# A hybrid decoder layer on 8 cores: the sum for the norm of x1 moved into the second up product, x1 turned behind the FFN and read in PSUM, value copies waited for one by one

## The chip, the cores and the metric

One Trainium2 chip, all 8 of its cores, one launch. Each core computes 128 of the 1024 tokens (and the two tokens ahead of them, which the convolution needs) and exchanges nothing with the others. The metric is the device time of the slowest core in microseconds, the median of the runs.

## The reference

One layer on x (1024 tokens, 1024 features), in float32:

```
h = rms_norm(x);  z = h @ w_in
y_ret = silu(g) * group_norm(retention(q, k, v))
y_mla = softmax(q_m k_m^T, causal) @ v_m
x1 = x + rms_norm(concat(y_ret, y_mla) @ w_o)

u = causal_conv3(rms_norm(x1) @ w_up)            # 2 x 2816 columns
x2 = x1 + rms_norm((gelu(u_gate) * u_up) @ w_down)

e = (p @ w_ple) * sigmoid(x2 @ w_ple_gate + b)
out = x2 + rms_norm(e)
```

Each `rms_norm` is `y * rsqrt(mean(y*y) + eps) * g`.

## The kernel before

The program is written out by hand: each of the five engines has one list of instructions, in the order of its function (`tensor_program`, `scalar_program`, `vector_program`, `pool_program`, `sync_program`), and semaphores are all that binds the lists together. No scheduler moves anything. A wait stops its engine's whole list. SyncE loads the weights as units of 128 x 1024 float32 (512 KB) through a ring of 15 slots: unit u is asked for when unit u - 15 has been used.

Layout: until the FFN's hidden activations, features lie on the partitions and the core's 130 tokens in the columns ("turned"); `m.x1` is x1 in this form, 8 blocks of 128 features. From the down projection on, tokens lie on the partitions and features in the columns ("rows"). So x1 is needed twice: turned, for the FFN's input, and in rows, for the sum x2 = x1 + norm(f). `turn_x1` makes rows of it with 8 transposes on TensorE (L1888).

A float32 product of TensorE shows as two records in the trace, a transpose as one. PSUM has 8 banks, `ps[:, b, :]`, each 512 float32 wide. Products that need speed are made of two halves (`float32r`, high and low part), in three passes: high x high, high x low, low x high; a weight's high part is copied by ScalarE (`part_hi`, L1016), its low part is a subtraction on VectorE (`part_lo`, L1422).

The order of the work around the change, with its lines:

1. **Value products and output projection.** TensorE makes the value products of four pairs of heads, one after the other, into banks 4 to 7 (L1855, semaphore `uv_done`). ScalarE copies pairs 0 and 2 to `m.mix` (L988), VectorE pairs 1 and 3 (L1374); all four add to one semaphore, `y_mla`. TensorE waits for its value 4, then runs the attention half of the output projection: 8 blocks of 4 products (`add_mix`, L1811); the other half was added earlier.
2. **First norm.** Squares, sum with a matrix of ones, root; VectorE, GpSimd and ScalarE make x1 and ScalarE its gained copy `m.h_own` (L1000). The norm of x1 itself is not applied to `h_own` but to the FFN's up products, so they can start before it is known.
3. **Front of the FFN.** Units come in the order gate 0, gate 1, up 0, up 1, gate 2, up 2, gate 3, up 3, down 0, gate 4, up 4, down 1, and so on, the down product three tiles behind (`FF_ORDER`). The first two go together (`project_two`, L1915), waiting for one block of `h_own` at a time. `project` (L1614) does one unit of 8 products. After up 0 stands `turn_x1` (to banks 4 and 5), after up 1 the sum over x1's squares, `sum_added` (L1608), whose operand VectorE reduces first (L1184, `x1_added`).
4. **Behind the sum.** `root` is ScalarE's part of the inverse root (L833, L835), `rstd` VectorE's refinement of it (L1168 to L1170), which ends in `m.norm`. ScalarE next copies the turned x1 from banks 4 and 5 to `m.x1_rows` (L1007), then loads the table for GELU with a tiny instruction (L1008). For each tile j, VectorE norms the up products (`norm_up`, L1418), ScalarE does the last tap of the convolution (`tap`, L1025), VectorE the other two (L1431), ScalarE the GELU (L1032), VectorE the product and its two halves (L1446 to L1449). `down(j)` on TensorE (L1901) waits for the low part of its weight and for these halves; `down(0)` also for `x1_rows`, since it writes banks 4 and 5.
5. **Behind the FFN.** TensorE puts the bias of the gate into banks 6 and 7 (L1953) and runs 4 products that nobody reads (`keep_warm`, L1620, into bank 0). ScalarE squares and sums f (L1044), GpSimd makes its inverse root (L757), VectorE adds x2 by blocks of 256 columns (`add_x2`, L1476). TensorE turns x2 (`turn_x2`, L1941, banks 0 and 1), ScalarE and VectorE split it (L1053, L1481), and the gate products follow (L1945).

## Time and profile before

| | us |
|---|---|
| median of 3 runs | 353.21 |
| lowest, next | 352.15, 353.21 |
| the profiled execution | 352.86 |
| its span, first to last instruction, slowest core (core 3) | 351.3 |
| the spans of the 8 cores | 348.3 to 351.3 |
| TensorE busy in the span | 336.6 (96%) |
| VectorE, ScalarE, GpSimd busy | 216.1, 157.0, 67.8 |

All times below are of core 3, counted from its first instruction. A row of the timeline gives start, duration, engine, line, what is written from what, and how many records are merged into the row; in brackets stand the idle time of the engine ahead of it and what ended that. The ends of TensorE's records are modelled and contain the time until the result has landed, so a row's duration is longer than the step from its start to the next row's.

### The profile page before, as it was taken

What the parts mean: (1) busy time and instruction counts of PE and PEld (TensorE: products, weight loads), DVE (VectorE), ACT (ScalarE), POOL (GpSimd) and SP (SyncE); (2) the same over time, 40 slices, a digit from 0 to 9 for tenths busy, and PEclk for the clock granted to TensorE, in tenths of its full rate; (3) what the DMA queues carried; (4) which work ended last, traced back from release to release, by engine and by line L of the source; (5) the groups of instructions that cost most, each with busy time, mean ns of one, the idle gap of its engine ahead of it and who ended that gap; (6) DMA issues with size and microseconds to landing.
All of it is one profiled execution on the core that took longest, in us unless ns stands there. A gap on an engine that the chain in (4) does not pass through costs nothing.

```text
span 351.3 us, 7374 instructions; the slowest of 8 cores (348.3 to 351.3 us)
## 1 busy us (share of the span) xinstructions
PE 336.6 (96%) x2394; PEld 306.2 (87%) x2394; DVE 216.1 (62%) x476; ACT 157.0 (45%) x328; POOL 67.8 (19%) x105
## 2 busy tenths in 40 slices
PE   6989999999999999999999999989999999999992
PEld 6878889899899999978888986989999999999692
DVE  0689896258233155777458135488877666886884
ACT  3475713424212142854456115455544343554663
POOL 2232566326144080022121100000000000000003
PEclk9899999999999999999999999999999999999998
DMA  6998499432100089990000059998999999996001
GB/s 158 305 323 305 150 339 312 163 119 74 49 2 0 2 247 315 327 371 18 0 3 1 2 177 299 343 352 253 311 325 323 315 313 319 336 305 230 2 1 60
DMA packets 20057, 68.92 MB, mean 196 GB/s; under 512 B 2226, under 2 KB 3634, under 8 KB 20020
## 3 DMA queue, kind: packets, MB, share of 16 engines
q1 hardware_dynamic: 19444, 67.58, 59.1%
q10 hardware_dynamic: 576, 0.87, 0.9%
q8 instruction: 20, 0.33, 0.4%
q14 instruction: 17, 0.14, 0.2%
HBM read 67.92 MB, written 0.52 MB: 195 GB/s over the span
## 4 chain that ended last, share of the span: by engine, by line
PE 81%; DMA 5%; DVE 4%; issue 3%; ACT 3%; SPq 2%; DVEq 0%; POOLq 0%; POOL 0%; ACTq 0%
PE banks L1614 25%; PE banks L1533 22%; PE banks L1901 9%; DMA w_raw<-in_w_kvl 5%; PE banks L1811 4%; PE banks L1800 3%; PE banks L1772 3%; PE banks L1945 3%; PE banks L1784 2%; PE banks L1915 1%; PE banks L1766 1%; PE banks L1590 1%; SPq L613 1%; SPq L619 1%; PE banks L1672 1%
## 5 line engine op out<-in xcount | busy, mean ns | idle before, releaser
L1614 PEld LDWEIGHTS banks<-h_own,unit_slot 128*128 128x128 f32 x832 | 96.8, 191 | 1.7
L1614 PE MATMUL banks<-h_own,unit_slot 128*128 128x130 f32 x832 | 97.6, 275 | 0.0
L1533 PE MATMUL banks<-w_kvl,x_part 128*128 128x336 f32 (+1 forms) x504 | 94.5, 347 | 2.8 <-ACT w_kvl L775 1.6
L1533 PEld LDWEIGHTS banks<-w_kvl,x_part 128*128 128x128 f32 x504 | 84.2, 191 | 11.8 <-issue 3.9
L1025 ACT ACTIVATE conv_acc<-up_normed,gains 128x128 f32<-128x128 f32 x44 | 19.3, 486 | 26.5 <-DVE up_normed L1418 26.3
L1901 PE MATMUL banks<-part,ffn_inner 128*128 128x512 f32 x88 | 27.8, 406 | 1.3 <-DVE part_rows L1422 1.3
L1143 DVE SCALAR_TENSOR_TENSOR rope_products<-banks,rstd_x,rope_cos 128x512 f32<-128x512 f32 x8 | 6.0, 750 | 32.8 <-PE banks L1533 32.4
L1431 DVE SCALAR_TENSOR_TENSOR conv_acc<-up_normed,gains,conv_acc 128x128 f32<-128x128 f32 x88 | 25.0, 347 | 1.4 <-ACT conv_acc L1025 1.4
L806 ACT ACTIVATE lat_raw<-banks,rstd_x 128x160 f32<-128x160 f32 x8 | 3.1, 392 | 49.6 <-PE banks L1533 49.6
L757 POOL TENSOR_TENSOR rstd_row<-total_row,neghalf 128x1 f32<-128x1 f32 x2 | 1.1, 551 | 113.6 <-DVE total_row L1465 113.6
L1084 DVE SCALAR_TENSOR_TENSOR w_kvl<-w_raw,w_kvl 128x592 fp32r<-128x592 f32 x16 | 14.6, 925 | 13.4 <-ACT w_kvl L775 13.4
L748 POOL TENSOR_SCALAR probs<-probs,inverse 128x1024 f32<-128x1024 f32 (+1 forms) x9 | 10.1, 1119 | 52.8 <-DVE inverse L1336 52.8
L1901 PEld LDWEIGHTS banks<-part,ffn_inner 128*128 128x128 f32 x88 | 15.9, 188 | 4.1 <-issue 1.5
L1016 ACT ACTIVATE part<-unit_slot 128x1024 fp32r<-128x1024 f32 x18 | 18.6, 1042 | 0.0
L1032 ACT ACTIVATE gelu<-conv_acc 128x128 f32<-128x128 f32 x22 | 6.8, 310 | 22.7 <-DVE conv_acc L1431 22.7
L1901 PE MATMUL banks<-part_rows,ffn_inner 128*128 128x512 f32 x44 | 16.2, 408 | 0.0
L1811 PE MATMUL banks<-mix,unit_slot 128*128 128x130 f32 x128 | 15.3, 276 | 0.7 <-DVE mix L1374 0.7
L1422 DVE TENSOR_TENSOR part<-unit_slot,part 128x1024 fp32r<-128x1024 f32 x13 | 15.8, 1218 | 0.2 <-issue 0.2
L1343 DVE TENSOR_TENSOR probs_T<-banks,probs_T 128x512 fp32r<-128x512 f32 x16 | 10.3, 685 | 9.0 <-ACT probs_T L952 9.0
L1418 DVE TENSOR_TENSOR up_normed<-banks,norm_own 128x260 f32<-128x260 f32 x22 | 9.4, 426 | 10.3 <-PE banks L1614 10.1
L1811 PEld LDWEIGHTS banks<-mix,unit_slot 128*128 128x128 f32 x128 | 14.7, 191 | 0.9 <-issue 0.9
L1422 DVE TENSOR_TENSOR part<-unit_slot,part_rows 128x1024 fp32r<-128x1024 f32 x12 | 14.5, 1217 | 0.1
(236 smaller groups left out, 554.8 us busy)
## 6 DMA issues: line engine op xcount, KB each, us to landing
unit_slot<-in_units SPq DMA_DIRECT2D x98, 512.0 KB, 7.5
w_raw<-in_w_kvl SPq DMA_DIRECT2D x7, 596.0 KB, 13.5
x_row<-in_x_rows SPq DMA_DIRECT2D x8, 512.0 KB, 7.2
x_raw<-in_x_turned SPq DMA_DIRECT2D x6, 512.0 KB, 5.6
row_gains<-in_row_gains SPq DMA_DIRECT2D x2, 512.0 KB
mask_raw<-in_masks SPq DMA_DIRECT2D x1, 640.0 KB, 6.7
consts<-in_consts SPq DMA_DIRECT2D x1, 582.0 KB, 9.9
x_own<-in_x_own SPq DMA_DIRECT2D x1, 520.0 KB, 8.8
```

Source lines behind the costliest of these rows:

```text
L1016: act.activation(m.parts[0][i % PARTS], m.slots[u % RING], ACT.Copy).then_inc(s.part_hi, 1)
L1025: act.activation(m.acc[:, j % 2, i, :], m.up[:, j % 2, i, HALO:OWN], ACT.Identity, scale=m.gains[:, C_TAP2 + c:C_TAP2 + c + 1], bias=m.gai ...
L1084: dve.scalar_tensor_tensor(m.w[1][:, k, cols], m.w_raw[:, k, cols], m.w_in[:, k, 0:1], m.w[0][:, k, cols].bitcast(F32), ALU.mult, ALU.subt ...
L1422: dve.tensor_tensor(m.parts[1][i % PARTS], m.slots[MOVING[i] % RING], m.parts[0][i % PARTS].bitcast(F32), ALU.subtract).then_inc(s.part_lo, 1)
L1431: return dve.scalar_tensor_tensor(acc, z[:, i, HALO - back:OWN - back], m.gains[:, tap + c:tap + c + 1], acc, ALU.mult, ALU.add)
L1533: last = pe.matmul(out, m.x[xi][t][:, k, :], m.w[wi][:, k, a:b], start=(k == 0 and xi + wi == 0), stop=(k == KD - 1 and (xi, wi) == end))
L1614: last = pe.matmul(out, w[:, k, :], acts[:, k, :], start=(k == 0), stop=(k == KD - 1))
L1772: last = pe.matmul(out, lat[a], m.lat_T[b][:, cols], start=False, stop=(a == 1))
L1800: last = pe.matmul(ps[:, 6, 0:width], m.lat_parts[a][:, t, :], m.all_T[b][:, t, 0:width], start=(t == 0 and a + b == 0), stop=(t == TILES ...
L1811: return pe.matmul(ps[:, MIX_BANKS[b // 2], (b % 2) * OWN:(b % 2 + 1) * OWN], w[:, k * P:(k + 1) * P], m.mix[:, k, :], start=(k == 0 and b ...
L1901: last = pe.matmul(ps[:, 4 + c, :], m.f[a][:, j % F_SLOTS, :], column_half(m.parts[b][j % PARTS], c), start=(j == 0 and a + b == 0), stop= ...
L1945: return pe.matmul(gate_bank(ps, q), m.x2_T[a][:, k, :], column_block(m.parts[b][(FF_TILES + k) % PARTS], q), start=False, stop=(k == KD - ...
```

## The change

1. The four value copies add to two semaphores, `y_even` (ScalarE's) and `y_odd` (VectorE's). TensorE no longer waits for all of them ahead of the output projection; in the first block, each of the four products waits for its own copy.
2. `project` can run something in its middle; up 1 is called so that the sum for the norm of x1 stands between its fourth and its fifth product.
3. `turn_x1` leaves the place behind up 0 and goes behind the bias products, where it replaces the four products that nobody reads. It writes banks 0 and 1. ScalarE's two copies of it, their semaphore and the buffer `x1_rows` are gone (the buffer shared its place with `out_rows`, so no other buffer moves), and so is the wait of `down(0)` for them.
4. `add_x2` reads x1 in PSUM, by `x1_rows(ps, i)`, and waits at each block for the half that it reads. The turned x2 goes to banks 4 and 5 instead of 0 and 1.

```diff
+def x1_rows(ps, i):
+
+    return ps[:, i // 2, (i % 2) * COLS:(i % 2 + 1) * COLS]
...
     for pair in range(0, PAIRS, 2):
         act.wait_ge(s.uv_done, pair + 1)
-        act.activation(m.mix[:, PAIRS + pair, :], ps[:, 4 + pair, 0:OWN], ACT.Copy).then_inc(s.y_mla, 1)
+        act.activation(m.mix[:, PAIRS + pair, :], ps[:, 4 + pair, 0:OWN], ACT.Copy).then_inc(s.y_even, 1)
...
     root(ps[:, 7, 0:OWN], s.x1_sum, 4, D_MODEL)
-    for c in range(2):
-        act.wait_ge(s.x1_turned, c + 1)
-        act.activation(column_half(m.x1_rows, c), ps[:, 4 + c, :], ACT.Copy).then_inc(s.x1_rows, 1)
     own(act.activation(m.lat_junk[:, 0:1], m.ones[:, 0:1], ACT.Gelu_apprx_tanh))
...
-        dve.tensor_copy(m.mix[:, PAIRS + pair, :], ps[:, 4 + pair, 0:OWN]).then_inc(s.y_mla, 1)
+        dve.tensor_copy(m.mix[:, PAIRS + pair, :], ps[:, 4 + pair, 0:OWN]).then_inc(s.y_odd, 1)
...
-    dve.wait_ge(s.x1_rows, 2)
     def add_x2(i):
-        dve.scalar_tensor_tensor(column_block(m.x2, i), column_block(m.f_gained, i), m.rstd_row[:, 0:1], column_block(m.x1_rows, i), ALU.mult,
+
+        dve.wait_ge(s.x1_turned, i // 2 + 1)
+        dve.scalar_tensor_tensor(column_block(m.x2, i), column_block(m.f_gained, i), m.rstd_row[:, 0:1], x1_rows(ps, i), ALU.mult,
                                  ALU.add).then_inc(s.x2_ready, 1)
...
-    def project(u, out, acts):
+    def project(u, out, acts, between=None):
 
         w = take(u).rearrange("p (k c) -> p k c", k=KD)
         for k in range(KD):
+            if between and k == KD // 2:
+                between()
...
-    pe.wait_ge(s.y_mla, PAIRS)
     for b in range(KD):
         for k in range(PAIRS, KD):
+            if b == 0:
+                pe.wait_ge((s.y_even, s.y_odd)[k % 2], (k - PAIRS) // 2 + 1)
             last = add_mix(b, k)
...
-                last = pe.transpose(ps[:, 4 + c, i * P:(i + 1) * P], m.x1[:, 4 * c + i, HALO:OWN], m.ident)
+                last = pe.transpose(ps[:, c, i * P:(i + 1) * P], m.x1[:, 4 * c + i, HALO:OWN], m.ident)
...
-        if j == 0:
-            pe.wait_ge(s.x1_rows, 2)
...
-            project(U_FF + i, ps[:, (0, 1, 6, 7)[j % 4], z * OWN:(z + 1) * OWN], m.h_own)
-        if (kind, j) == ("up", 0):
-            turn_x1()
-        if (kind, j) == ("up", 1):
-            sum_added(s.x1_added, s.x1_sum)
+            out = ps[:, (0, 1, 6, 7)[j % 4], z * OWN:(z + 1) * OWN]
+            if (kind, j) == ("up", 1):
+                project(U_FF + i, out, m.h_own, lambda: sum_added(s.x1_added, s.x1_sum))
+            else:
+                project(U_FF + i, out, m.h_own)
...
-            last = pe.transpose(ps[:, i % 2, k * P:(k + 1) * P], m.x2[:, (2 * i + k) * P:(2 * i + k + 1) * P], m.ident)
+            last = pe.transpose(ps[:, 4 + i % 2, k * P:(k + 1) * P], m.x2[:, (2 * i + k) * P:(2 * i + k + 1) * P], m.ident)
...
-    keep_warm(F_WAIT, bank=0)
+    turn_x1()
```

What the engines are given, in order, at the three places. TensorE at the output projection, before (`o_lat` are the attention's results, `mix` the copies, `unit_slot` a weight unit; a row's waits stand in brackets):

```order
L1855 MATMUL banks<-o_lat,unit_slot_60 64x130 [waits x_first_in10,av_copied]
L1855 MATMUL banks<-o_lat,unit_slot_60 64x130 x7
L1811 MATMUL banks<-mix,unit_slot_61 128x130 [waits y_mla,x_first_in11]
L1811 MATMUL banks<-mix,unit_slot_61 128x130 [waits x_first_in11] x3
L1811 MATMUL banks<-mix,unit_slot 128x130 [waits unit_in0] x4
```

and now:

```order
L1855 MATMUL banks<-o_lat,unit_slot_60 64x130 [waits x_first_in10,av_copied]
L1855 MATMUL banks<-o_lat,unit_slot_60 64x130 x7
L1811 MATMUL banks<-mix,unit_slot_61 128x130 [waits y_even,x_first_in11]
L1811 MATMUL banks<-mix,unit_slot_61 128x130 [waits y_odd,x_first_in11]
L1811 MATMUL banks<-mix,unit_slot_61 128x130 [waits y_even,x_first_in11]
L1811 MATMUL banks<-mix,unit_slot_61 128x130 [waits y_odd,x_first_in11]
L1811 MATMUL banks<-mix,unit_slot 128x130 [waits unit_in0] x4
```

The one wait for all copies has become four, one at each product of the first block; the blocks behind it are as they were.

TensorE at the front of the FFN, before, from the second row of up 0 on (`x_112` is x1, `consts` holds the identity, slot 59 has up 1, slot 60 gate 2):

```order
L1614 MATMUL banks<-h_own,unit_slot_58 128x130 x7
L1888 MATMUL banks<-consts,x_112 128x128 x8
L1614 MATMUL banks<-h_own,unit_slot_59 128x130 [waits x_first_in02]
L1614 MATMUL banks<-h_own,unit_slot_59 128x130 x7
L1608 MATMUL banks<-root_own,ones 128x130 [waits x1_added]
L1614 MATMUL banks<-h_own,unit_slot_60 128x130 [waits x_first_in10]
```

and now:

```order
L1614 MATMUL banks<-h_own,unit_slot_58 128x130 x7
L1614 MATMUL banks<-h_own,unit_slot_59 128x130 [waits x_first_in02]
L1614 MATMUL banks<-h_own,unit_slot_59 128x130 x3
L1606 MATMUL banks<-root_own,ones 128x130 [waits x1_added]
L1614 MATMUL banks<-h_own,unit_slot_59 128x130 x4
L1614 MATMUL banks<-h_own,unit_slot_60 128x130 [waits x_first_in10]
```

The eight turns are gone from here, and the sum with `ones` stands four products into up 1. ScalarE in the same place, before and then now (`x_rows` is the buffer `x1_rows`):

```order
L833 ACTIVATE root_own<-banks,eps 128x130 [waits x1_sum]
L835 ACTIVATE norm_own<-root_own 128x130 [waits root_ready]
L1007 ACTIVATE x_rows<-banks 128x512 [waits x1_turned] x2
L1008 ACTIVATE lat_junk<-ones 128x1
L1025 ACTIVATE conv_acc<-up_normed,gains 128x128 [waits act_own,up_normed]
L1032 ACTIVATE gelu<-conv_acc 128x128 [waits conv_read]
```

```order
L833 ACTIVATE root_own<-banks,eps 128x130 [waits x1_sum]
L835 ACTIVATE norm_own<-root_own 128x130 [waits root_ready]
L1005 ACTIVATE lat_junk<-ones 128x1
L1022 ACTIVATE conv_acc<-up_normed,gains 128x128 [waits act_own,up_normed]
L1029 ACTIVATE gelu<-conv_acc 128x128 [waits conv_read]
```

Its two copies are gone, so the table load (ahead of `lat_junk`) follows the root directly. TensorE behind the FFN, before (`x_129` is x2):

```order
L1953 MATMUL banks<-bias_rows,ones 128x512 [waits row_gains_in,up_normed]
L1953 MATMUL banks<-bias_rows,ones 128x512
L1620 MATMUL banks<-ones 128x128 x4
L1941 MATMUL banks<-consts,x_129 128x128 [waits x2_ready]
L1941 MATMUL banks<-consts,x_129 128x128
...
L1945 MATMUL banks<-part_116,x_T_132 128x256 [waits part_hi,x2_hi]
```

and now (`x_112` is x1, `x_128` x2):

```order
L1950 MATMUL banks<-bias_rows,ones 128x512 [waits row_gains_in,up_normed]
L1950 MATMUL banks<-bias_rows,ones 128x512
L1887 MATMUL banks<-consts,x_112 128x128 x8
L1938 MATMUL banks<-consts,x_128 128x128 [waits x2_ready]
L1938 MATMUL banks<-consts,x_128 128x128
...
L1942 MATMUL banks<-part_115,x_T_131 128x256 [waits part_hi,x2_hi]
```

The turns of x1 stand where the four products with `ones` stood, ahead of the turns of x2.

## Rows read from the trace of the kernel before

**Rows 1.** Waits of TensorE, 200 to 345 us (waiter <- releaser: us, times, longest)
```profile
PE banks L1901 <- DVE part_rows L1422: 1.3, 1, 1.3
PE banks L1811 <- DVE mix L1374: 0.7, 1, 0.7
```
**Rows 2.** Timeline at the value copies (start, us, engine, line, work)
```profile
201.72 1.11 PE L1855 MATMUL banks<-o_lat,unit_slot 128*64 128x130 f32 x16
203.50 7.40 PE L1811 MATMUL banks<-mix,unit_slot 128*128 128x130 f32 x64 [0.67 <-DVE mix L1374]
...
202.26 0.28 ACT L988 ACTIVATE mix<-banks 128x130 f32<-128x130 f32 x1 [0.68 <-PE banks L1855]
...
202.95 0.29 DVE L1374 COPY mix<-banks 128x130 f32<-128x130 f32 x1 [0.17 <-PE banks L1855]
```
**Rows 3.** Timeline of TensorE at the front of the FFN
```profile
215.87 4.14 PE L1915 MATMUL banks<-h_own,unit_slot 128*128 128x130 f32 x32 [0.21 <-ACT h_own L1000]
...
221.64 1.04 PE L1888 MATMUL banks<-consts,x 128*128 128x128 f32 x8
222.51 1.96 PE L1614 MATMUL banks<-h_own,unit_slot 128*128 128x130 f32 x16
224.31 0.39 PE L1608 MATMUL banks<-root_own,ones 128*128 128x130 f32 x2
...
233.17 0.47 PE L1901 MATMUL banks<-part,ffn_inner 128*128 128x512 f32 x1 [1.31 <-DVE part_rows L1422]
...
234.65 3.74 PE L1614 MATMUL banks<-h_own,unit_slot 128*128 128x130 f32 x32
...
239.62 3.74 PE L1614 MATMUL banks<-h_own,unit_slot 128*128 128x130 f32 x32
```
**Rows 4.** Timeline of ScalarE and of VectorE in the same stretch
```profile
225.25 0.31 ACT L835 ACTIVATE norm_own<-root_own 128x130 f32<-128x130 f32 x1
225.47 1.07 ACT L1007 ACTIVATE x_rows<-banks 128x512 f32<-128x512 f32 x2
226.56 1.28 ACT L1008 ACT_TABLE_LOAD   x1
...
228.20 0.88 ACT L1025 ACTIVATE conv_acc<-up_normed,gains 128x128 f32<-128x128 f32 x2
...
220.01 2.06 DVE L1184 TENSOR_REDUCE root_own<-squares 128x130 f32<-128x1040 f32 x1 [2.14 <-ACT squares L1003]
...
227.00 0.43 DVE L1418 TENSOR_TENSOR up_normed<-banks,norm_own 128x260 f32<-128x260 f32 x1 [0.17 <-DVE norm_own L1170]
...
231.59 1.22 DVE L1422 TENSOR_TENSOR part_rows<-unit_slot,part 128x1024 fp32r<-128x1024 f32 x1
```
**Rows 5.** Timeline of TensorE and of VectorE behind the FFN
```profile
328.43 1.13 PE L1953 MATMUL banks<-bias_rows,ones 1*128 1x512 f32 x4
329.49 1.16 PE L1620 MATMUL banks<-ones 128*128 128x128 f32 x8
...
332.13 3.08 PE L1945 MATMUL banks<-part,x_T 128*128 128x256 f32 x24 [0.23 <-ACT x_T L1053]
...
330.47 1.27 DVE L1476 SCALAR_TENSOR_TENSOR x<-ffn_gained,rstd_row,x_rows 128x256 f32<-128x256 f32 x3 [0.27 <-POOL rstd_row L757]
...
343.69 0.42 DVE L1500 TENSOR_TENSOR ple_e<-banks,ple_sigmoid 128x256 f32<-128x256 f32 x1 [0.29 <-ACT ple_sigmoid L1061]
...
346.02 0.42 DVE L1505 TENSOR_TENSOR ple_gained<-ple_e,row_gains 128x256 f32<-128x256 f32 x1 [0.17 <-DVE rest_row L1503]
```
**Rows 6.** Window 225:230 (us; busy of PE, PEld, DVE, ACT, POOL; PEclk; DMA share; GB/s)
```profile
225.00:230.00 5.00, 5.00 (x47) 5.00 (x46) 2.77 (x9) 3.91 (x9) 0.00 (x0) 1.00 1.00 359
```
**Rows 7.** TensorE's first weight products, and the windows behind them
```profile
8.38 3.96 PE L1533 MATMUL banks<-w_kvl,x_part 128*128 128x512 f32 x12 [1.61 <-ACT w_kvl L775]
...
10.00:11.00 1.00, 1.00 (x5) 0.90 (x4) 0.86 (x2) 0.00 (x0) 0.00 (x0) 0.50 1.00 314
...
13.00:14.00 1.00, 1.00 (x6) 0.94 (x5) 1.00 (x2) 0.23 (x1) 0.94 (x1) 0.81 1.04 298
```

More of the change, by code:

```diff
@@ L38 @@
 WARM_UP = 12
-X1_WAIT = 0
-F_WAIT = 4
 POOL_X1 = (2,)
@@ L386, in place @@
     m.x1 = cols("x1", KD)
-    first = taken[0]
-    m.x1_rows = late("x1_rows", D_MODEL)
-    at_start(first)
     m.out = late("out_rows", D_MODEL)
@@ L496, in place @@
     s.uv_done = sem("uv_done")
-    s.y_mla = sem("y_mla")
+    s.y_even = sem("y_even")
+    s.y_odd = sem("y_odd")
     s.mix_sq = sem("mix_sq")
@@ L509, in place @@
     s.x1_turned = sem("x1_turned")
-    s.x1_rows = sem("x1_rows")
     s.row_gains_in = sem("row_gains_in")
@@ L1052, in scalar_program @@
         act.wait_ge(s.x2_turned, i + 1)
-        act.activation(quarter(m.x2_T[0], i), ps[:, i % 2, 0:COLS].rearrange("p (k n) -> p k n", k=2), ACT.Copy).then_inc(s.x2_hi, 1)
+        act.activation(quarter(m.x2_T[0], i), ps[:, 4 + i % 2, 0:COLS].rearrange("p (k n) -> p k n", k=2), ACT.Copy).then_inc(s.x2_hi, 1)
     for i in range(FF_TILES + 6, FF_TILES + KD):
@@ L1480, in x2_lo @@
         dve.wait_ge(s.x2_hi, i + 1)
-        dve.tensor_tensor(quarter(m.x2_T[1], i), ps[:, i % 2, 0:COLS].rearrange("p (k n) -> p k n", k=2),
+        dve.tensor_tensor(quarter(m.x2_T[1], i), ps[:, 4 + i % 2, 0:COLS].rearrange("p (k n) -> p k n", k=2),
                           quarter(m.x2_T[0], i).bitcast(F32), ALU.subtract).then_inc(s.x2_lo, 1)
@@ L1880, in tensor_program @@
         last.then_inc(s.unit_done, 1)
-    keep_warm(X1_WAIT)
     def turn_x1():
```

## The prediction

> **What bounds the kernel now.** I read the waits of TensorE behind 200 us first [rows 1]. The reader is to see how few there are: the longest is 1.3 us, ahead of the first product with a down-projection weight, the next 0.7 us, ahead of the attention half of the output projection. TensorE is the engine on the path from there to the last norm. So an edit here is worth the TensorE time that it takes out, or a wait that it shortens, and nothing else.
>
> The timeline of the value copies [rows 2] shows the second wait from inside. The value products end at 202.83 (201.72 + 1.11). Four copies out of PSUM follow them, ScalarE's first at 202.26 and VectorE's last at 202.95 to 203.24, and the 32 products with them begin at 203.50, 0.67 after TensorE fell idle.
>
> The timeline at the front of the FFN [rows 3] shows the first. Behind up 0, TensorE runs the eight turns of x1 (0.87 from start to start, 221.64 to 222.51), up 1 (1.80), and only then the sum for the norm, at 224.31. The engines behind it [rows 4] then need until 232.81 to have the low part of the first down weight ready: norm, table load, tap, convolution, GELU, the split of the weight. TensorE takes it up at 233.17, after 1.31 us of nothing, so it was free at 231.86.
>
> Behind the FFN [rows 5] TensorE waits whatever it does: two bias products, four fillers (eight records), and then x2 has to come from ScalarE, GpSimd and VectorE, the first add at 330.47.
>
> **The change part by part, on the clock of the profiled core.**
>
> *Value copies waited for one by one.* The output block that comes first has four products, each of which now waits for its own copy. The fourth is the only one that needs the last copy, and it can't begin before 203.50. Before, it began three products later, 203.50 + 3 x 0.23 = 204.19 (7.40 / 32 = 0.23 each). That is a gain of 0.69 at most. The first product can begin when the copy of 202.26 + 0.28 = 202.54 has come in; with the 0.26 that passed between the last copy's end and TensorE's start, at 202.80, when TensorE still has the value products until 202.83. Three products from there end at 203.52, so the upper bound is 0.67. What the three extra waits cost, no row shows alone. The nearest is the first FFN pair, which waits at each of eight features: 32 records in 4.14, against 32 in 3.74 where nothing waits [rows 3]. That is 0.40 over seven waits, 0.06 each, 0.17 for three. Both ends: 0.50 to 0.67 by these rows, and 0 if a stopped weight load costs each step as much as it saves. I take 0.55. Behind each waiting product stand all the later ones of the output projection, in order, and behind those both norms; that is why the term counts in full.
>
> *Turns of x1 out of the front.* Eight records fewer on TensorE ahead of the first down product: 0.87. They return behind the FFN, in the place of the eight filler records, which took 1.16 with TensorE waiting anyway. Started at 329.49, with 0.87 for all eight and about 0.2 until the last has landed, the second half is readable at 330.5; the first add needs only the first half (330.1) and begins at 330.47, the third add needs the second half and begins two adds later. Cost nothing, hidden by the wait for the x2 chain; if it weren't, 0.4 at most (the half turned last).
>
> *Sum for the norm inside up 1.* It moves ahead of the turns and of half of up 1, from 224.31 to 221.64 + 0.90 = 222.54, which is 1.77 earlier. It needs VectorE's reduction, which ends at 220.01 + 2.06 = 222.07 [rows 4], so 0.47 are to spare. If that cover were gone, TensorE would stand in the middle of up 1 for the difference, with the whole FFN queued behind it.
>
> *Copies of x1 gone from ScalarE.* They lie between the root of the norm and the table load. Before, VectorE norms up 0 at 227.00 to 227.43, but the first tap begins at 228.20, because ScalarE has copies (1.07) and table (1.28) first. After: the root chain ends at 225.56 - 1.77 = 223.79, table and what follows it take 228.20 - 226.56 = 1.64, so ScalarE is free at 225.43. VectorE norms up 0 at 225.23 to 225.66; with 0.12 between the engines (the last value product's end to the last copy's start [rows 2]) the tap begins at 225.78. That is 2.42 earlier, and what is late next is VectorE's norm, not ScalarE.
>
> *What this gives at the first down product.* From the tap on the chain is the same work, so the split weight ends at 232.81 - 2.42 = 230.39, and a product could begin at 230.75 (0.36 later, as before). TensorE is free at 231.86 - 0.87 = 230.99. The chain wins by 0.24, so the 1.31 of waiting goes whole, and TensorE is late next. Bounds: 1.31 at best; if the sum gained only the 0.87 of the turns, the product could begin at 233.17 - 0.87 - 0.65 = 231.65 (0.65 from the tap), and 0.65 of the 1.31 would go.
>
> The wait of the first down product for the row copies goes too, but they were long done (226.54). The later rounds repeat every 4.97 with no wait over the 1.3 and 0.7 of [rows 1], so the lead stays. Transfers run at up to 359 GB/s in this stretch [rows 6]; a round (234.65 to 239.62 in [rows 3], 4.97) takes three units of 524,288 bytes, 316 GB/s, and the ring asks for each unit 15 units ahead of its use, so TensorE's 2.7 us of lead don't run into them.
>
> *x1 read from PSUM in the last adds.* SBUF adds of this kind take 1.27 for three [rows 5]. One from PSUM isn't in the trace; the nearest pair is VectorE's product of 256 columns out of PSUM, 0.42, and out of SBUF alone, 0.42. One such add lies on the path; the two behind it now carry a wait of their own, and behind them VectorE's low parts of x2 and of the gate weights are queued, for which TensorE waits. Bounds 0 (by that pair) to 0.15 (a third of an add, 1.27 / 3 = 0.42), I take 0.06. The Trainium skill (Perfetto Trace Analysis, Optimizing Scalar/DVE Operations) says against this change that a VectorE instruction pays about 125 ns of access to PSUM and 60 ns to SBUF; by it the term would be 0.07. The equal 0.42 of the pair doesn't show that difference.
>
> Sum: 0.55 + 0.87 + 1.31 - 0.06 = 2.67. The profiled execution took 352.86 (span 351.3), so 350.2. The three runs shown have a median of 353.21, of which the lowest two (352.15, 353.21) lie around the profiled one, so I give its number unmoved.
>
> **The rivals.**
>
> *The clock falls behind the FFN.* TensorE's granted clock was at the lower level (0.50, 1.2 GHz) from 10.00 us on and came back within 13.00 to 14.00 (at 13.38, by the mean of 0.81), 3.4 us in all, after the engine had stood idle for 1.61 ahead of 8.38 [rows 7]. Behind the FFN it now has turns where it had products, between the biases' end (329.49) and the first gate product (332.13): 2.64 with turns and idle time alone. If turns don't hold the clock, a core loses half of 3.4, 1.7: 350.2 + 1.7 = 351.9. For it: the fall at the start needed less idle time. Against it: turns stream through the array as products do, and the eight in the front (with products all round) were followed by the full clock: the row of 225 to 230 has 1.00 [rows 6]. The Trainium skill (TensorE: Matmul & The Clock Gate, part 4) says that a transpose doesn't count as busy for this clock in the way a product does, which is this rival; No row here has turns alone, so the trace neither agrees nor disagrees.
>
> *The sum gains less.* If TensorE's sum is released late, or ScalarE's table load is the end of the chain, the first down product still waits: 0.65 of the 1.31 stays (the bound above), and the copies give 0.3: 350.2 + 0.66 + 0.25 = 351.1. For it: the margin of 0.24 is small. Against it: every duration in the chain is from rows.
>
> *The lead is given back.* Something behind (a late unit, the x2 chain) takes all but the value copies' gain: 352.3. Against it: rate and depth of the ring above. This is also the case in which the change does next to nothing.
>
> *Slower.* One mechanism, the clock again, at the same place: it falls at 332.13 and doesn't return while the gate products run, which are 96 records of 0.12 (24 took 3.08), 11.7 us in all. At half speed they take 11.7 longer: 361.9. It decides from a stretch of 5.3 us at the lower level on, since half of that is the whole gain. Against it: the products are dense, and dense products brought the clock back after 3.4 us at the start.
>
> **How the numbers follow.** Forecast 350.2: 0.59, own range 349.4 to 350.9. Clock fall of one stretch 351.9: 0.19. Less gained 351.1: 0.14. Given back 352.3: 0.03. Slower, 361.9: 0.03. Something unseen to the good, a stage that I think bound by another engine running over 2% of the kernel faster: 0.02. The range 349.2 to 352.1 holds the first three and runs' own spread of a few tenths. Two per cent, about what a measurement of this kernel can tell from no change, is 7.1 us, and the whole gain is 2.7, or 0.8%. So faster by over 2%: 0.02, within 0.95, slower by over 2% 0.03.
>
> **What would show it.** Value copies: the gap ahead of the output products falls from 0.67 to about 0.1, with small gaps inside the first four. Front: the sum stands between two halves of up 1, with no wait for the reduction; the table load follows the root at once; TensorE has no wait, or one under 0.3, at the first down product, which begins 2.7 us earlier (2.2 against the start of up 0). Behind: the turns end before the first add, the clock stays 1.00 until the last gate product. Wrong would be: a wait at the reduction, a wait over 0.3 at the first down product, a clock of 0.5 anywhere between 327 and 345, or a first add that waits for the turns.

## The result, and the profile after

The changed kernel took 348.85 us (median of 5 runs, 348.58 to 349.42); the kernel before, run beside it, 352.93. In some executions of any of these kernels the cores of one die show a lower granted clock and the time is several per cent longer (here one of the five of the kernel before, 398.23; the other four have a median of 352.59), and the ratios, and all medians from here on, leave such executions out. The ratio is 0.9895, with a 95% interval of 0.9879 to 0.9911: about 3.7 us less. The profiled execution took 349.42, against 352.86 before, 3.44 less. The forecast was 350.2, that is 2.67 less, so the kernel gained 0.77 more than the sum of its terms. The head of the page after:

```profile
span 347.9 us, 7359 instructions; the slowest of 8 cores (346.1 to 347.9 us)
PE 335.6 (96%) x2386; PEld 305.8 (88%) x2386; DVE 215.3 (62%) x476; ACT 155.9 (45%) x326; POOL 68.7 (20%) x105
```

TensorE is busy for the same share of a span that is 3.4 shorter. The slowest core is now core 2, before it was core 3, but both start the value products at 201.72, so from there on their clocks can be laid side by side. The waits of TensorE from 200 to 345 us (waiter <- releaser: us, times, longest):

```profile
PE banks L1938 <- DVE x L1474: 0.5, 1, 0.5
PE banks L1942 <- ACT x_T L1050: 0.2, 1, 0.2
PE banks L1912 <- ACT h_own L1000: 0.2, 1, 0.2
```

Both waits of [rows 1] are gone. What is left was there before too. The timeline of the changed kernel, beside [rows 2]:

```profile
201.72 1.11 PE L1855 MATMUL banks<-o_lat,unit_slot 128*64 128x130 f32 x16
202.26 0.28 ACT L988 ACTIVATE mix<-banks 128x130 f32<-128x130 f32 x1 [0.68 <-PE banks L1855]
...
202.84 4.40 PE L1811 MATMUL banks<-mix,unit_slot 128*128 128x130 f32 x37
...
202.96 0.29 DVE L1371 COPY mix<-banks 128x130 f32<-128x130 f32 x1 [0.17 <-PE banks L1855]
```

The output products begin at 202.84 instead of 203.50, while VectorE's last copy still runs, to 203.25. At the front of the FFN, beside [rows 3] and [rows 4]:

```profile
215.23 4.14 PE L1912 MATMUL banks<-h_own,unit_slot 128*128 128x130 f32 x32 [0.21 <-ACT h_own L1000]
219.21 2.85 PE L1614 MATMUL banks<-h_own,unit_slot 128*128 128x130 f32 x24
221.90 0.39 PE L1606 MATMUL banks<-root_own,ones 128*128 128x130 f32 x2
222.12 8.22 PE L1614 MATMUL banks<-h_own,unit_slot 128*128 128x130 f32 x72
230.10 0.48 PE L1898 MATMUL banks<-part,ffn_inner 128*128 128x512 f32 x1
...
219.36 2.05 DVE L1181 TENSOR_REDUCE root_own<-squares 128x130 f32<-128x1040 f32 x1 [2.14 <-ACT squares L1003]
...
223.17 1.28 ACT L1005 ACT_TABLE_LOAD   x1
...
225.11 0.88 ACT L1022 ACTIVATE conv_acc<-up_normed,gains 128x128 f32<-128x128 f32 x2 [0.44 <-DVE up_normed L1415]
...
228.51 1.21 DVE L1419 TENSOR_TENSOR part_rows<-unit_slot,part 128x1024 fp32r<-128x1024 f32 x1
```

The sum stands inside up 1 with no wait (the reduction ended at 221.41, 0.49 ahead), the table load follows the root, and the first down product starts with no idle time in front of it. Behind the FFN, beside [rows 5]:

```profile
325.36 1.13 PE L1950 MATMUL banks<-bias_rows,ones 1*128 1x512 f32 x4
...
326.42 1.09 PE L1887 MATMUL banks<-consts,x 128*128 128x128 f32 x8
...
327.41 1.26 DVE L1474 SCALAR_TENSOR_TENSOR x<-ffn_gained,rstd_row,banks 128x256 f32<-128x256 f32 x3 [0.27 <-POOL rstd_row L757]
...
328.04 0.80 PE L1938 MATMUL banks<-consts,x 128*128 128x128 f32 x4 [0.52 <-DVE x L1474]
...
329.07 3.09 PE L1942 MATMUL banks<-part,x_T 128*128 128x256 f32 x24 [0.23 <-ACT x_T L1050]
```

The turns end at 327.51, just behind the start of the first add, which waits for GpSimd's root and not for them (its half was turned by then). The three adds from PSUM take 1.26, as those from SBUF did (1.27). The windows of TensorE behind the FFN (columns as in [rows 6]) show no fall of the clock:

```profile
326.00:328.00 2.00, 1.52 (x12) 0.86 (x8) 1.71 (x5) 1.16 (x3) 0.56 (x1) 1.00 0.00 0
328.00:330.00 2.00, 1.74 (x12) 1.37 (x13) 1.65 (x4) 1.45 (x3) 0.00 (x0) 1.00 0.00 0
```

Stage by stage on the two slowest cores, each length from start to start:

| stage | before | after | gain | forecast |
|---|---|---|---|---|
| value products to the first FFN product | 14.15 | 13.51 | 0.64 | 0.55 |
| first FFN product to the sum for the norm | 8.44 | 6.67 | 1.77 | 1.77 |
| sum to the first down product | 8.86 | 8.20 | 0.66 | 0.41 |
| first down product to the first add | 97.30 | 97.31 | -0.01 | 0 |
| first add to the first gate product | 1.66 | 1.66 | 0 | -0.06 |
| first gate product to the end of the last | 12.55 | 12.20 | 0.35 | 0 |

They sum to 3.41 of the 3.4 in the span. The last row is one that no step of the prediction had. It shows in the chain of work that ended last. Before:

```profile
337.08 4.61 PE banks L1945 x39
341.69 0.12 issue
341.81 1.32 PE banks L1945 x9
```

and after:

```profile
334.01 5.70 PE banks L1942 x48
```

Before, TensorE had to stop for the low part of the last gate weight: it ended at 341.66 (340.44 + 1.22, below), and the next weight load of TensorE (engine PEld) began behind it, with 0.29 idle ahead:

```profile
341.78 0.53 PEld L1945 LDWEIGHTS banks<-part,x_T 128*128 128x128 f32 x4 [0.29 <-issue]
```

Going back from there along VectorE, an instruction that is late in the kernel before is the third low part of x2:

```profile
335.53 0.38 ACT L1053 ACTIVATE x_T<-banks 128x256 fp32r<-128x256 f32 x1 [1.24 <-PE banks L1941]
...
336.37 0.42 DVE L1481 TENSOR_TENSOR x_T<-banks,x_T 128x256 fp32r<-128x256 f32 x1 [0.85 <-ACT x_T L1053]
...
340.44 1.22 DVE L1422 TENSOR_TENSOR part<-unit_slot,part 128x1024 fp32r<-128x1024 f32 x1
```

Its high part ended at 335.91, and it began 0.46 later. In the changed kernel the same pair stands 0.10 apart (332.85 to 332.95):

```profile
332.47 0.38 ACT L1050 ACTIVATE x_T<-banks 128x256 fp32r<-128x256 f32 x1 [1.25 <-PE banks L1938]
...
332.95 0.43 DVE L1479 TENSOR_TENSOR x_T<-banks,x_T 128x256 fp32r<-128x256 f32 x1 [0.51 <-ACT x_T L1050]
```

All eight cores of either kernel agree with these stages to some hundredths, except that the first is up to 0.09 longer on the other cores of the kernel before. So the trace left four questions: is the first row of the table the value copies alone; where do the 0.25 at the first down product come from; what is the 0.36 on VectorE (0.46 less 0.10); and did the turns hold the clock, or would it have held anyway? The experiments take them in turn. In the first two groups of runs the kernel before had medians of 352.13 (`y_alone`, `x2_banks`, `three_waits`, `one_wait`) and 352.21 (`sum_behind`, `copies_back`, `turns_twice`, `no_fill`).

### The profile page after: what moved, and what is told of

Its sections match the earlier page's. It is cut to its first block, busy times and chain, and to the rows that moved or that the text cites. A ratio compares the mean times of both kernels' runs of the same rounds, so it can differ in the third digit from the quotient of the medians.

```text
span 347.9 us, 7359 instructions; the slowest of 8 cores (346.1 to 347.9 us)
## 1 busy us (share of the span) xinstructions
PE 335.6 (96%) x2386; PEld 305.8 (88%) x2386; DVE 215.3 (62%) x476; ACT 155.9 (45%) x326; POOL 68.7 (20%) x105
## 4 chain that ended last, share of the span: by engine, by line
PE 92%; DVE 3%; DMA 2%; ACT 1%; issue 1%; DVEq 0%; POOLq 0%; POOL 0%; SPq 0%; ACTq 0%
PE banks L1531 31%; PE banks L1614 27%; PE banks L1898 9%; PE banks L1811 4%; PE banks L1800 3%; PE banks L1772 3%; PE banks L1942 3%; PE banks L1784 2%; DMA x_second<-in_x_turned 2%; PE banks L1912 1%; PE banks L1766 1%; PE banks L1588 1%; PE banks L1672 1%; PE banks L1692 1%; PE banks L1713 1%
## 5 line engine op out<-in xcount | busy, mean ns | idle before, releaser
L1531 PEld LDWEIGHTS banks<-w_kvl,x_part 128*128 128x128 f32 x504 | 85.2, 193 | 11.7 <-issue 3.8
L1081 DVE SCALAR_TENSOR_TENSOR w_kvl<-w_raw,w_kvl 128x592 fp32r<-128x592 f32 x16 | 14.6, 924 | 11.4 <-ACT w_kvl L775 11.3
```

Of the source, the lines that this page charges most:

```text
L1081: dve.scalar_tensor_tensor(m.w[1][:, k, cols], m.w_raw[:, k, cols], m.w_in[:, k, 0:1], m.w[0][:, k, cols].bitcast(F32), ALU.mult, ALU.subt ...
L1531: last = pe.matmul(out, m.x[xi][t][:, k, :], m.w[wi][:, k, a:b], start=(k == 0 and xi + wi == 0), stop=(k == KD - 1 and (xi, wi) == end))
```

## Experiments

### The value copies alone

`y_alone` is the kernel before with part 1 of the change (the copies add to the two semaphores as there; the diff shows TensorE's side):

```diff
-    pe.wait_ge(s.y_mla, PAIRS)
     for b in range(KD):
         for k in range(PAIRS, KD):
+            if b == 0:
+                pe.wait_ge((s.y_even, s.y_odd)[k % 2], (k - PAIRS) // 2 + 1)
```

> The kernel before with the four value copies on two semaphores and waited for one by one, nothing else. Theory A (the wait is worth the step by which the output products begin earlier): they begin within 0.03 us of the value products' modelled end instead of 0.67 later, the 64 records take 7.40 to 7.45, and everything behind is 0.64 us earlier; time about 352.0 against 352.6. Rival (the waits stop TensorE's weight loads): the 64 records take 7.6 or more and under 0.5 is gained.

It took 351.38, a ratio of 0.9975 (0.9961 to 0.9988), 0.9 us less by the ratio (0.4 to 1.4). The timeline of TensorE:

```profile
200.34 1.11 PE L1856 MATMUL banks<-o_lat,unit_slot 128*64 128x130 f32 x16
201.46 7.42 PE L1812 MATMUL banks<-mix,unit_slot 128*128 128x130 f32 x64
```

The gap is gone: 1.12 from value products to output products, where it was 1.78 to 1.87 on the eight cores before. The 64 records took 7.42 instead of 7.40, so the three extra waits cost 0.02, not the 0.17 of the neighbouring row that I had taken as a bound. From the value products to the first FFN product it is 13.50 to 13.52 on all eight cores, where it was 14.15 on the profiled core of the kernel before and 14.19 on most others: the part is worth 0.64 to 0.68, about its upper bound of 0.67.

### VectorE's late low part: banks, waits, place

Three things differ close to that instruction between the two kernels: the bank that x2 is turned into, the waits ahead of the adds, and where the instructions stand in VectorE's list. (A fourth, that the adds read x1 from PSUM, is answered by `three_waits` and `one_wait` below.) `x2_banks` is the kernel before with the turned x2 in banks 4 and 5; what reads it on ScalarE and VectorE follows:

```diff
-            last = pe.transpose(ps[:, i % 2, k * P:(k + 1) * P], m.x2[:, (2 * i + k) * P:(2 * i + k + 1) * P], m.ident)
+            last = pe.transpose(ps[:, 4 + i % 2, k * P:(k + 1) * P], m.x2[:, (2 * i + k) * P:(2 * i + k + 1) * P], m.ident)
```

> The kernel before with the turned x2 in banks 4 and 5 instead of 0 and 1, nothing else. In the kernel before, VectorE's third low part of x2 begins 0.46 us after ScalarE's high part has ended, in the changed kernel 0.10 after it, and the gate products are 0.35 shorter there. Theory B (a bank is what it waits for): here the third low part begins 0.10 after the high part and the gate products take 0.35 us less, time 352.3. Theory C (its place in VectorE's list of instructions, which three new waits have moved): nothing changes, 0.46 stays.

`three_waits` is the kernel before with a wait, long fulfilled, ahead of the second, third and fourth add. That gives VectorE the same number of waits as in the changed kernel (one taken out, four put in):

```diff
     def add_x2(i):
+        if i:
+            dve.wait_ge(s.x1_rows, 2)
```

> The kernel before with a wait that is long fulfilled (for the row copies of x1) ahead of each of the second to fourth add of x2, so that VectorE's list has three instructions more ahead of the third low part of x2, as in the changed kernel. Theory C (place in the list): the third low part of x2 begins about 0.10 us after ScalarE's high part instead of 0.46, and the last gate products no longer wait 0.1 to 0.35 for VectorE's last weight part; 0.35 us earlier at the end, time 352.3. Theory B (bank): 0.46 and the time stay.

`one_wait` is the changed kernel with a single wait for both halves of the turned x1, which brings the number back to that of before:

```diff
-        dve.wait_ge(s.x1_turned, i // 2 + 1)
+        if i == 0:
+            dve.wait_ge(s.x1_turned, 2)
```

> The changed kernel with one wait for both halves of the turned x1 ahead of the first add of x2, none ahead of the others: three instructions fewer in VectorE's list. Theory C: the stall comes back, the third low part of x2 begins about 0.46 us after ScalarE's high part and the end is 0.35 us later, time about 349.2 against 348.9. Theory B: no stall; only the first add may begin up to 0.1 later, since it now waits for the second half of the turns.

`x2_banks` took 352.21, ratio 0.9997 (0.9986 to 1.0008): no difference. ScalarE's and VectorE's rows of its slowest core:

```profile
335.43 0.39 ACT L1053 ACTIVATE x_T<-banks 128x256 fp32r<-128x256 f32 x1 [1.25 <-PE banks L1941]
336.29 0.42 DVE L1481 TENSOR_TENSOR x_T<-banks,x_T 128x256 fp32r<-128x256 f32 x1 [0.88 <-ACT x_T L1053]
```

The low part still starts 0.47 after the high part ends. The banks have nothing to do with it. `three_waits` took 351.69, ratio 0.9986 (0.9974 to 0.9997), and in its rows the delay is 0.11:

```profile
334.12 0.38 ACT L1053 ACTIVATE x_T<-banks 128x256 fp32r<-128x256 f32 x1 [1.25 <-PE banks L1943]
334.61 0.42 DVE L1483 TENSOR_TENSOR x_T<-banks,x_T 128x256 fp32r<-128x256 f32 x1 [0.51 <-ACT x_T L1053]
```

Its gate products took 12.18 to 12.22 on the eight cores. A kernel became faster by three waits that wait for nothing. `one_wait` took 349.40, ratio 0.9921 (0.9898 to 0.9944). By time it can't be told from the changed kernel, whose interval it overlaps. By its rows it can: the delay of 0.46 was back, with the adds still reading from PSUM, and with gate products of 12.54 to 12.57 on seven cores, and the first add came 0.22 later, as it now waited for the second half too. On the eighth core, core 0, the gate products took 13.84; its rows are below, with the clock.

Do the waits have to stand at the adds? `early_waits` puts the same three far ahead, in the FFN, into the kernel before:

```diff
     for j in range(FF_TILES):
+        if j in (5, 6, 7):
+            dve.wait_ge(s.x1_rows, 2)
         norm_up(j)
```

> The kernel before with three fulfilled waits (for the row copies of x1) in VectorE's list, one each ahead of the norms of up 5, 6 and 7, some 90 us before the place of the stall; the adds of x2 are untouched. The run with three such waits at the adds took the 0.46 us between ScalarE's third high part of x2 and VectorE's low part down to 0.10, and the gate products from 12.55 to 12.21. Theory C (the place in the list counts, by the number of instructions ahead): the same here, 0.10 and 12.21, though the waits stand far off. Rival D (the waits next to the adds change how VectorE runs them): 0.46 and 12.55 stay.

This and the last two experiments ran on another chip. There TensorE's granted clock was 0.81 to 0.82 in the FFN (240 to 320 us) on all cores of the three kernels traced, and the kernel before, which was not traced there, took 374.18. So only lengths behind the FFN, where the clock was 1.00 again, can be compared with those above. `early_waits` took 373.62, ratio 0.9953 (0.9904 to 1.0003), unresolved by time. Its rows:

```profile
357.07 0.38 ACT L1053 ACTIVATE x_T<-banks 128x256 fp32r<-128x256 f32 x1 [1.26 <-PE banks L1943]
357.56 0.42 DVE L1483 TENSOR_TENSOR x_T<-banks,x_T 128x256 fp32r<-128x256 f32 x1 [0.51 <-ACT x_T L1053]
```

0.10 to 0.11 again, and gate products of 12.20 to 12.22 on all eight cores. That speaks against what the waits do at the adds, and against the spacing of the adds. But the run has no counterpart: no kernel without the three waits was traced on this chip, so that the delay would have been there without them is assumed from the other chips. Over all runs of this study the delay is 0.45 to 0.48 on all eight cores of five kernels (before, `y_alone`, `x2_banks`, `one_wait`, `no_fill`), whose lists have no wait more than before ahead of that instruction, and 0.09 to 0.11 on all eight cores of the eight others, whose lists have three more. Such a wait is an instruction of its own: the pages count 7374 instructions for the kernel before and 7377 for `three_waits`, 7359 for the changed kernel and 7356 for `one_wait`. So the delay comes and goes with three waits more or less ahead in the list. That it is the place in the list, and not something else about a wait, is the reading that fits best; other numbers than three, and instructions other than waits, were not tried. Why the place would matter (fetching the list is what comes to mind) no run shows.

### The front: which end is late

`sum_behind` is the changed kernel with the sum behind up 1 again:

```diff
-                project(U_FF + i, out, m.h_own, lambda: sum_added(s.x1_added, s.x1_sum))
+                project(U_FF + i, out, m.h_own)
+                sum_added(s.x1_added, s.x1_sum)
```

> The changed kernel with the sum for the norm of x1 behind up 1 again (turns and copies stay out of the front). The sum begins 0.90 us later. In the changed kernel the low part of the first down weight ends 0.37 before the first down product begins, and a released product needs 0.36: by that the margin is only 0.01 to 0.05 us. Theory A: nearly all of the 0.90 shows as a wait ahead of the first down product, time 0.8 to 0.9 later, 349.7. Rival (the sum's place is hidden behind the other edits): under 0.3 later.

`copies_back` is the changed kernel with ScalarE's two copies back between root and table load (what they copy is not used), and with the first down product's wait for them; the buffer and the semaphore are back too:

```diff
     root(ps[:, 7, 0:OWN], s.x1_sum, 4, D_MODEL)
+    for c in range(2):
+        act.activation(column_half(m.x1_rows, c), ps[:, 4 + c, :], ACT.Copy).then_inc(s.x1_rows, 1)
...
         pe.wait_ge(s.f_hi, j + 1)
+        if j == 0:
+            pe.wait_ge(s.x1_rows, 2)
```

> The changed kernel with ScalarE's two copies of 512 columns out of banks 4 and 5 put back between the root and the table load (what they copy is not used) and the first down product's wait for them. Table load 1.07 us later, ScalarE free at 225.8 instead of 224.7, the first tap at about 225.8 instead of 225.1: 0.65 to 0.7 later, and as much of wait ahead of the first down product, time 0.65 later. Rival (ScalarE has slack here): under 0.2.

`turns_twice` is the changed kernel with eight more turns behind up 1, into banks 4 and 5, which nobody reads (`turn_x1` is given the first bank, and that its semaphore stays as it is):

```diff
                 project(U_FF + i, out, m.h_own, lambda: sum_added(s.x1_added, s.x1_sum))
+                turn_x1(4, False)
```

> The changed kernel with eight more turns of x1 (into banks 4 and 5, not read) behind up 1 in the front of the FFN, so that only TensorE's own work grows. Theory A (TensorE is what the first down product waits for): the first down product begins 0.87 us later and the time is 0.87 longer. Rival (the split of the weight is late anyway): less than 0.5, since the turns fill a wait.

Against the same runs of the kernel before: `sum_behind` 349.37, ratio 0.9915 (0.9894 to 0.9936); `copies_back` 349.57, 0.9923 (0.9902 to 0.9944); `turns_twice` 349.51, 0.9916 (0.9899 to 0.9933). Each gives back some 0.7 to 1 us of the change, but their intervals overlap each other's and that of the changed kernel (up to 0.9911), so the stages decide. TensorE and VectorE in `sum_behind`:

```profile
221.89 7.33 PE L1614 MATMUL banks<-h_own,unit_slot 128*128 128x130 f32 x64
229.75 0.47 PE L1898 MATMUL banks<-part,ffn_inner 128*128 128x512 f32 x1 [0.53 <-DVE part_rows L1419]
...
228.28 1.22 DVE L1419 TENSOR_TENSOR part_rows<-unit_slot,part 128x1024 fp32r<-128x1024 f32 x1
```

in `copies_back`:

```profile
229.49 0.48 PE L1906 MATMUL banks<-part,ffn_inner 128*128 128x512 f32 x1 [0.42 <-DVE part_rows L1425]
...
227.91 1.22 DVE L1425 TENSOR_TENSOR part_rows<-unit_slot,part 128x1024 fp32r<-128x1024 f32 x1
```

and in `turns_twice`:

```profile
222.10 1.04 PE L1887 MATMUL banks<-consts,x 128*128 128x128 f32 x8
...
230.06 0.48 PE L1899 MATMUL banks<-part,ffn_inner 128*128 128x512 f32 x1
```

With the sum 0.89 later, the down product comes 0.78 later and waits; with the copies back, the stage from sum to down product goes from 8.20 to 8.87 and it waits; with the turns doubled it comes 0.88 later and does not wait. So in the changed kernel TensorE is late, and the chain over ScalarE and VectorE is ahead of it by only 0.89 - 0.78 = 0.11. The ends are nearly tied: any one of the three edits undone costs 0.7 to 0.9 by itself, and the next edit of this kind would have to shorten both.

One thing in these rows was not forecast. The released product starts 0.25 after the low part has ended in `sum_behind` (229.50 to 229.75; 0.25 or 0.26 on all eight cores), but 0.36 after it in `copies_back` (229.13 to 229.49) and in the kernel before. Those two have one more fulfilled wait ahead of the product, the one for the row copies; `sum_behind` and the changed kernel don't. So a fulfilled wait seems to cost 0.11 here, right behind a wait that has just been released, and the whole margin of 0.11 would come from its removal. No run takes it out alone.

The rows also say where 0.25 of the forecast was lost. In `sum_behind` the product starts 0.78 later than it did, yet the idle time printed is 0.53: 0.25 less. Idle time is counted from the modelled end of the row ahead, 221.89 + 7.33 = 229.22; a product with nothing to wait for starts before that end. In the kernel before the 32 records of 234.65 end at 238.39 by the model [rows 3], and the next row starts at 238.15, 0.24 earlier:

```profile
238.15 1.63 PE L1901 MATMUL banks<-part,ffn_inner 128*128 128x512 f32 x6
```

### Did the turns hold the clock

`no_fill` is the kernel before without the four products that nobody reads (`F_WAIT` is how many):

```diff
-F_WAIT = 4
+F_WAIT = 0
```

> The kernel before without the four products that nobody reads behind the FFN, so that TensorE is idle from the end of the bias products to the first turn of x2, about 1.6 us. If idle time there can bring the clock down, some core shows a granted clock under 1.00 in the gate products, and its end is up to 1.7 us later. Then the changed kernel, which has turns in this place and a clock of 1.00 on all cores, shows that turns hold the clock. If the clock stays at 1.00 on all cores here too, neither the fillers nor the turns matter for it, and the time is that of the kernel before (352.6) to 0.2.

It has only two comparable executions (353.71 and 354.24), so it has no ratio. Its profile answers. Core 1, the slowest, in front of the gate products:

```profile
330.08 1.08 PE L1941 MATMUL banks<-consts,x 128*128 128x128 f32 x4 [1.54 <-DVE x L1476]
331.37 5.26 PE L1945 MATMUL banks<-part,x_T 128*128 128x256 f32 x24 [0.20 <-ACT x_T L1053]
```

and a window of core 4:

```profile
332.00:334.00 2.00, 2.00 (x11) 2.00 (x11) 2.00 (x4) 0.82 (x1) 0.00 (x0) 0.50 0.03 8
```

After 1.54 to 1.55 idle, the clock fell to its lower level (0.50) on seven of eight cores, and their gate products took 14.06 to 14.82 instead of 12.55: 1.5 to 2.3 us, a price in the order of the rival's 1.7. So the stretch is one where the clock can fall, and something has to stand in it. The changed kernel has only turns there. Its eight cores stayed at 1.00, and so did all 24 of `sum_behind`, `copies_back` and `turns_twice`, which ran on the same chip as `no_fill`. The stretch without products is no shorter in them: from the end of the biases to the first gate product it is 2.57 to 2.58, and in `no_fill` 2.58 to 2.59 on five of the seven cores that fell. In `one_wait` the idle time ahead of the turns of x2 was 0.73 instead of 0.52 on all eight cores, and one of them fell, core 0:

```profile
326.40 0.96 PE L1939 MATMUL banks<-consts,x 128*128 128x128 f32 x4 [0.73 <-DVE x L1475]
327.44 4.38 PE L1943 MATMUL banks<-part,x_T 128*128 128x256 f32 x24
```

```profile
327.00:328.00 1.00, 0.93 (x4) 0.60 (x3) 0.64 (x3) 0.83 (x3) 0.00 (x0) 0.50 0.00 0
```

Is it the turns, or would the changed kernel hold without them? `turns_early` moves them ahead of the last down product, so that the gap is empty; `fill_two` puts two products between the halves of the turns. First `turns_early`:

```diff
+            if j == FF_TILES - 1:
+                pe.wait_ge(s.up_normed, FF_TILES)
+                turn_x1()
             down(j)
...
     add_bias(1)
-    turn_x1()
```

> The changed kernel with the turns of x1 ahead of the last down product, so that nothing but idle time (about 1.6 us) stands between the bias products and the first turn of x2. The turns are then on the path: 0.87 us longer. Theory E (turns hold the clock in the changed kernel): without them in the gap most cores fall to 0.50 in the gate products, which take 1.5 us longer or more, as in the kernel before without its fillers (12.55 to 14.07 on most cores); in all 2.4 us longer. Rival F (the clock would have held anyway in the changed kernel): 0.87 longer and 1.00 on all cores.

and `fill_two`:

```diff
+                if c and i == 0:
+                    keep_warm(2, bank=1)
                 last = pe.transpose(ps[:, c, i * P:(i + 1) * P], m.x1[:, 4 * c + i, HALO:OWN], m.ident)
```

> The changed kernel with two products that nobody reads (four records, 0.44 us) between the two halves of the turns of x1, in TensorE's idle time ahead of the first turn of x2 (0.52). Theory: nothing that the path needs comes later, the idle time falls to about 0.1, the time is that of the changed kernel to 0.2 (348.9), and the clock stays 1.00 on all cores. Rival: the second half of the turns comes too late for the third add of x2 and the time is up to 0.4 longer.

`turns_early` has one comparable execution (374.55), so no ratio. In its profile seven of eight cores fell, with gate products of 13.19 to 13.74 where the eighth had 12.22; core 3, timeline and windows:

```profile
348.31 1.00 PE L1941 MATMUL banks<-consts,x 128*128 128x128 f32 x4 [1.54 <-DVE x L1474]
```

```profile
348.00:350.00 2.00, 1.66 (x7) 1.13 (x8) 1.64 (x5) 0.97 (x3) 0.00 (x0) 0.69 0.00 0
350.00:352.00 2.00, 2.00 (x11) 2.00 (x11) 2.00 (x4) 1.69 (x2) 0.00 (x0) 0.50 0.05 12
```

`fill_two` took 372.75, ratio 0.9952 (0.992 to 0.9983), with gate products of 12.18 to 12.22 and the clock at 1.00 in that stretch: the lengths of the changed kernel. The products added nothing to them. The changed kernel itself was not run on this chip, so neither time can be set against its own; `fill_two` and `turns_early` together show, on one chip, what an empty gap costs.

## Why the prediction was right, and where its steps were off

**Value copies.** Right mechanism, 0.64 in place of 0.55. The step that was off is the price of a fulfilled wait, 0.06 each, taken from the first FFN pair. `y_alone` has 0.02 for three. The row compared had other reasons for its extra 0.40, and they stay open.

**Sum inside up 1.** Right: 1.77 by the forecast and 1.77 in the trace, and the reduction had 0.49 to spare (0.47 forecast).

**Turns and copies out of the front.** The mechanism was right: the whole wait went and TensorE is late next. The mis-sized term is the wait, 1.31. It had been read off the row as idle time, and TensorE's modelled end makes that too short; with the 0.24 by which a product can start before that end, the wait was worth 1.55, and turns and wait together 2.43 instead of 2.18. The margin of 0.24 between chain and TensorE measured 0.11. The same 0.24 would have left nothing of it. What is there fits the 0.11 by which a released product starts sooner where the wait for the row copies is gone (0.25 after the low part in place of the 0.36 that the prediction took over); the prediction had put the removal of this wait at nothing, since the copies were long done.

**Turns behind the FFN at no cost.** Right. First down product to first add is 97.30 before and 97.31 after, and first add to first gate product 1.66 in both.

**Adds from PSUM.** 0.06 was forecast, nothing was found: 1.26 for three from PSUM, 1.27 from SBUF. The Trainium skill (Perfetto Trace Analysis, Optimizing Scalar/DVE Operations) gives about 60 ns of access per VectorE instruction to SBUF and about 125 to PSUM. In this form (256 columns, one of the two large operands from PSUM) the trace shows none of the 65 between them.

**A step that was missing.** 0.35 of the gain lies in the gate products, where the prediction had nothing. It had seen the added waits as a possible cost only. That three more of them in VectorE's list take away a delay of 0.36 could not be had from their own price; this part of the gain is luck; but the delay itself stood in the profile of before, as 0.85 of idle time behind a releaser that had ended 0.46 earlier, and the prediction did not ask why.

**The rivals.** The fall of the clock did not come. The trace of before could not tell; the runs do: turns alone between the biases and x2 held the clock on 32 of 32 cores in four kernels, one profiled execution each, and with the gap empty it fell on seven of eight in two. The Trainium skill (TensorE: Matmul & The Clock Gate, part 4) says that a transpose doesn't count as busy for the clock as a product does. By that rule the changed kernel would have been like `no_fill` and `turns_early`; for these float32 turns the traces disagree. Whether turns hold the clock as well as products do isn't shown. And the rival was not far off: 0.21 more of idle time and one core in eight fell. "The sum gains less" and "the lead is given back" both fell: no wait at the first down product, rounds of 4.97 as before. The slower case never had its ground.

In the sum: 2.67, and 0.09 for the copies, 0.25 for the wait, 0.06 for the adds and 0.35 for the gate products, less 0.01 between down product and first add, make 3.41, the 3.4 by which the span shrank; the other 0.03 of the 3.44 lies around the span.

## What to carry to other kernels

What a wait of TensorE is worth is not the idle time in its row: add the step by which its rows otherwise overlap (0.24 here), and compare the margin of the next-late chain with that, since here it was as large as the forecast margin. Where an instruction starts well after its releaser ended (0.46 here, 0.10 in the changed kernel), ask about it even if the change doesn't touch it; here three harmless waits ahead took it away. Work that has to be done somewhere can go where TensorE stands idle ahead of dense products: here it was free, and it kept the clock up in place of products that nobody read.

## What the runs showed of the hardware that was not expected

- A delay of 0.36 us on VectorE, on all eight cores, came and went with three fulfilled waits ahead in its list (0.45 to 0.48 in five kernels, 0.09 to 0.11 in eight others), at the adds and, on a chip without a counterpart, far ahead of them. Its cause is open.
- Fulfilled waits on TensorE cost 0.02 for three between products. Right behind a wait that was released late, a down product came 0.36 after its releaser with one more fulfilled wait and 0.25 without; that the wait is the cause is not isolated.
- Eight float32 transposes in a gap of 2.65 us (start of the first turn of x1 to the first gate product) kept the granted clock at 1.00, with 0.52 of idle time within it, on 32 of 32 cores. With 0.73 of idle time beside the same turns one core in eight fell, and with 1.54 and no turns seven in eight, at 1.0 to 2.3 us each.
- One chip granted a clock of 0.81 to 0.82 in the FFN (240 to 320 us), where the others granted 1.00, and the kernel before took 374.18 on it against 352.13. The gate products had the same length there (12.20 to 12.22); the stage from value products to the first FFN product was longer too (14.6 to 15.1 in `early_waits`, against 14.15 to 14.24).
